# A decoder trunk with expert retrieval: gathered v sums replaced by dense sums for half of the tokens, u and v work in stages

## The edit

The expert part is cut into six stages of 256 gathers: u of pair 1 (with the trunk of pair 2 between), u of pair 2, v of pair 2 (with the trunk of pair 3 between), u of pair 3 (with the trunk of pair 4), u of pair 4, v of pair 4. Pairs 1 and 2 belong to layer 1, pairs 3 and 4 to layer 2. For pairs 1 and 3 no v row is gathered. For every token a dense row of weights over all 128 x 128 experts is made on chip instead: the experts' two key numbers become one-hot matrices (ScalarE makes the first, VectorE the second with the weight in it), TensorE multiplies them, and ScalarE copies the product into an array of 2 x 64 KB per partition. Then the whole v table of the layer (64 MB) is read in order in 64 pieces of 1 MB, and TensorE multiplies each with the dense weights of both blocks. That runs beside the u gathers of pairs 2 and 4. The making of the weights of the first block is spread over the last part of the stage before, that of the second over the first 40 slots.

The array of weights lies over the trunk's buffers, weights and constants, some of which are loaded again; x of the first two blocks is written out and read back. u and v rows share one ring of 12 rows (10 or 6 of them for u). In the v stage with a trunk, VectorE takes 7 of 8 v rows in the trunk's first part (before: every second), and the trunk's phases before the routing take 78% of the slots (before: 124 of 231). In the last stage it takes each fourth row, as before, and the first 18.

```diff
-PAIRS = BLOCKS // 2
-STEPS = DEPTH * PAIRS
-PAIR = 2 * P
-PER_STEP = 2 * SLOTS
-GATHERS = STEPS * PER_STEP
-U_RING, V_RING, DIAG_RING = 6, 6, 5
-LAG = TOPK + 4
-DIAG_LEAD, POOL_LAG = 2, 4
-TRUNK_AT, ROUTE_AT, DONE_AT = LAG + 2, 146, PER_STEP - 3
-def of_vector(t):
-    step, slot = divmod(t, PER_STEP)
-    if step == STEPS - 1:
-        return t % 4 == 3
-    return t % 2 == 1 if TRUNK_AT <= slot + LAG < ROUTE_AT else t % 16 == 15
-BY_VECTOR = [of_vector(t) for t in range(GATHERS)]
+GROUPS = [(0, 0, 2), (0, 2, 2), (1, 0, 2), (1, 2, 2)]
+STEPS = len(GROUPS)
+MOST = 2 * P
+STAGE = 2 * SLOTS
+STAGES = [("u", 0, 1), ("u", 1, None), ("v", 1, 2), ("u", 2, 3), ("u", 3, None), ("v", 3, None)]
+GATHERS = STAGE * len(STAGES)
+DENSE = 2
+FOUR, GROUPS_OF_FOUR = 4, P // 4
+ROWS, DIAG_RING = 12, 5
+BESIDE_HOTS, BESIDE_STREAM, STREAM = 10, 6, 3
+EARLY = 40
+DIAG_LEAD, POOL_LAG = 2, 8
+ALONE = 18
+def beside(n):
+    at = [e for e, (_, _, m) in enumerate(STAGES) if m == n][0]
+    lo, hi = STAGE * at + (2 if STAGES[at][0] == "u" else 8), STAGE * (at + 1) - 16
+    return lo, lo + (hi - lo) * 78 // 100, hi
+def of_vector(e, r):
+    n = STAGES[e][2]
+    if r < ALONE:
+        return True
+    if n is None:
+        return r % 4 == 3
+    return r % 8 != 0 if STAGE * e + r < beside(n)[1] else r % 16 == 15
...
+        gates = [arena[:, (1 - b) * KEYS * P:(2 - b) * KEYS * P].rearrange("p (i t) -> p i t", t=P) for b in range(2)]
+        first_keyT, weightT = sb("first_keyT", [P, P]), arena[:, 2 * KEYS * P:2 * KEYS * P + P]
+        second_keyT = [dots[:, b] for b in range(2)]
+        hots = [rows[:, BESIDE_HOTS + i].rearrange("p (a t k) -> p a t k", a=2, t=FOUR) for i in range(2)]
+        keys_int = rows[:, ROWS - 1, 0:2 * SLOTS].bitcast(u32).rearrange("p (a s) -> p a s", a=2)
+        keys_of = rows[:, ROWS - 1, 2 * SLOTS:4 * SLOTS].rearrange("p (a s) -> p a s", a=2)
...
+        def tensor_dense(pe, d):
+            m = 2 * d
+            for b in range(2):
+                yield f"xt{b}"
+                out = take(pe, f"d{d}.x{b}", f"xe{b}")
+                pe.wait_ge(sig("weights"), PEER_H * (2 * m + b + 1))
+                pe.wait_ge(sig("decoded"), 2 * d + b + 1)
+                for i in range(2):
+                    T.transpose(out[:, blk[i]], keys_of[:, i], ident)
+                full(T.transpose(out[:, blk[2]], wgt[:, b], ident), f"d{d}.x{b}")
+                for i in range(GROUPS_OF_FOUR):
+                    yield f"s{b}.{i}"
+                    at_g = (2 * d + b) * GROUPS_OF_FOUR + i
+                    out = take(pe, f"d{d}.s{b}.{i}", f"w{b}.{i}")
+                    pe.wait_ge(sig("hot1"), at_g + 1)
+                    pe.wait_ge(sig("hot2"), at_g + 1)
+                    for t in range(FOUR):
+                        last = T.matmul(out[:, blk[t]], hots[i % 2][:, 0, t], hots[i % 2][:, 1, t], start=True, stop=True)
+                    full(last, f"d{d}.s{b}.{i}")
+            for j in range(KEYS // 2):
+                yield f"d{j}"
+                if j == 0:
+                    outs = [take(pe, f"d{d}.a{half}", "xa") for half in range(2)]
+                    sums = [[acc[:, 0:512], acc[:, 512:1024]], outs]
+                    for b in range(2):
+                        wait_freed(pe, f"d{d}.s{b}.{GROUPS_OF_FOUR - 1}")
+                    if d:
+                        pe.wait_ge(sig("x_done"), 2 * m)
+                pe.wait_ge(sig(f"stream{j % STREAM}"), 16 * stream_use(d, j))
+                for i in range(2):
+                    key, row = 2 * j + i, rows[:, BESIDE_STREAM + 2 * (j % STREAM) + i]
+                    for b in (1, 0):
+                        for half in range(2):
+                            last = T.matmul(sums[b][half][:, 0:512], gates[b][:, key], row[:, 512 * half:512 * half + 512],
+                                            start=(key == 0), stop=(key == KEYS - 1))
+                            if key == KEYS - 1 and b:
+                                full(last, f"d{d}.a{half}")
+                made(last, "down")
...
+        def scalar_dense(act, d, chain):
+            n = 2 * d + 1
+            for b in range(2):
+                yield f"xe{b}"
+                bank = wait_full(act, f"d{d}.x{b}")
+                if d or b:
+                    act.wait_ge(sig("hot2"), (2 * d + b) * GROUPS_OF_FOUR)
+                S.activation(first_keyT[:], bank[:, 0:P], ACT.Copy)
+                S.activation(second_keyT[b], bank[:, P:2 * P], ACT.Copy)
+                freed(S.activation(weightT, bank[:, 2 * P:3 * P], ACT.Copy), f"d{d}.x{b}")
+                wait_freed(act, f"d{d}.x{b}")
+                for i in range(GROUPS_OF_FOUR + 1):
+                    if i < GROUPS_OF_FOUR:
+                        yield f"h{b}.{i}"
+                        if i >= 2:
+                            wait_full(act, f"d{d}.s{b}.{i - 2}")
+                        hot = hots[i % 2][:, 0]
+                        for t in range(FOUR):
+                            at_t = FOUR * i + t
+                            ins = S.activation(hot[:, t], iota, ACT.Abs, scale=-1.0, bias=first_keyT[:, at_t:at_t + 1])
+                        chain(ins)
+                        made(S.activation(hot, hot, ACT.Relu, scale=-1.0, bias=1.0), "hot1")
+                    if i:
+                        yield f"w{b}.{i - 1}"
+                        if i == 1 and b == 0:
+                            act.wait_ge(sig("spilled"), 16 * (d + 1))
+                            wait_freed(act, f"{n}.n11")
+                        if i == 1 and b == 1:
+                            act.wait_ge(sig("gate"), nth(n, "gate", 1))
+                        bank = wait_full(act, f"d{d}.s{b}.{i - 1}")
+                        four = slice(FOUR * (i - 1), FOUR * i)
+                        freed(S.activation(gates[b][:, :, four].rearrange("p i t -> p t i"), bank[:].rearrange("p (t i) -> p t i", t=FOUR), ACT.Copy),
+                              f"d{d}.s{b}.{i - 1}")
 
...
+        def vector_dense(dve, d, chain):
+            m = 2 * d
+            for b in range(2):
+                yield f"x{b}"
+                if b:
+                    wait_full(dve, f"d{d}.s0.{GROUPS_OF_FOUR - 1}")
+                chosen = idx[:, m % 2, b * SLOTS:(b + 1) * SLOTS]
+                V.tensor_scalar(keys_int[:, 0], chosen, 7, KEYS - 1, ALU.logical_shift_right, ALU.bitwise_and)
+                chain(V.tensor_scalar(keys_int[:, 1], chosen, KEYS - 1, None, ALU.bitwise_and))
+                made(V.tensor_copy(keys_of, keys_int), "decoded")
+                for i in range(GROUPS_OF_FOUR):
+                    yield f"h{b}.{i}"
+                    if i == 0:
+                        wait_freed(dve, f"d{d}.x{b}")
+                    if i >= 2:
+                        wait_full(dve, f"d{d}.s{b}.{i - 2}")
+                    for t in range(FOUR):
+                        at_t = FOUR * i + t
+                        ins = V.tensor_scalar(hots[i % 2][:, 1, t], iota, second_keyT[b][:, at_t:at_t + 1], weightT[:, at_t:at_t + 1],
+                                              ALU.is_equal, ALU.mult)
+                    made(ins, "hot2")
+            yield "xa"
+            dve.wait_ge(sig("x_back"), 16 * (d + 1))
+            wait_down(dve, d, KEYS // 2)
+            halves = [slice(512 * half, 512 * half + 512) for half in range(2)]
+            for half, at_h in enumerate(halves):
+                bank = wait_full(dve, f"d{d}.a{half}")
+                freed(V.tensor_tensor(early_X[:, 1, at_h], bank[:], early_X[:, 1, at_h], ALU.add), f"d{d}.a{half}")
+            for at_h in halves:
+                made(V.tensor_tensor(early_X[:, 0, at_h], acc[:, at_h], early_X[:, 0, at_h], ALU.add), "x_done")
 
...
         def vector_program(dve):
             chain = InOrder(dve, "vector_chain")
+            trunk_run(0, vector_tracks(dve, 0, chain)).all()
+            run = spread = None
+            for s in range(GATHERS):
+                n, d = starts(s)
+                if n is not None:
+                    run = trunk_run(n, vector_tracks(dve, n, chain))
+                if d is not None:
+                    spread = dense_run(d, [vector_dense(dve, d, chain)])
+                if KIND[s] == "u":
+                    u, b, at_s = u_slot(s)
+                    m = b // 2
                     if at_s == 0:
                         dve.wait_ge(sig("rs5"), nth(m, "rs5", 1))
                         dve.wait_ge(sig("gate"), nth(m, "gate", 1))
+                        dve.wait_ge(sig("n2w_in"), 16 * (GROUPS[m][0] + 1))
+                        if u:
+                            dve.wait_ge(sig("u_used"), u)
+                        made(V.scalar_tensor_tensor(h2[:], x_of(b), sm["rs5"][:, b % 2:b % 2 + 1], n2w_wide[:], ALU.mult, ALU.mult), "h2")
                         dve.wait_ge(sig("h2"), b + 1)
+                    row = wait_row(dve, s)
                     if at_s == 0 and b >= 2:
                         dve.wait_ge(sig("gelu"), (b - 1) * PEER_H)
```

(102 more changed lines are left out.)

811 lines of the change are left out of this document (426 added, 385 removed).

## The computation

```python
def block(xb):                                   # 128 tokens
    q = (xb @ w_q).reshape(Tb, PEER_HEADS, 2, half)
    s = jnp.einsum('thpd,pkd->thpk', q, sub_keys).astype(jnp.float32)
    sv, si = lax.top_k(s, PEER_TOPK)             # 8 heads, 2 halves, 16 of 128 keys
    ...
    eidx = i1 * N_KEYS + i2                      # one of 128 x 128 experts
    g = jax.nn.softmax(cv, axis=-1)
    u = u_tab[eidx]                              # 128 experts per token, rows of 1024 floats
    v = v_tab[eidx]
    a = jax.nn.gelu(jnp.einsum('thkd,td->thk', u, xb).astype(jnp.float32), approximate=False)
    return jnp.einsum('thk,thkd->td', (g * a).astype(v.dtype), v)
```

## Baseline

| | before |
|---|---|
| timed runs, median (range) | 3541.8 us (3537.16 to 3546.82) |
| profiled execution, its time and its span | 3523.71 us, 3521.9 us |
| TensorE busy | 2708.9 us (77%) |
| VectorE busy | 2349.4 us (67%) |
| ScalarE busy | 768.8 us (22%) |
| GpSimd busy | 2311.1 us (66%) |
| granted TensorE clock, mean | 0.903 |
| moved by DMA | 1187.53 MB, mean 337 GB/s |
| of it by GpSimd's queue (the gathers) | 1073.87 MB |

### One profiled run, no edit

The page is one execution under the profiler, slowest core; times in us unless marked ns, Lnnn a source line. Parts: engine busy times, 40 slices in busy tenths (PEclk is TensorE's granted clock), DMA queues, the critical chain, the costliest instruction groups (busy, mean ns, idle before and its releaser), DMA issues.

```text
span 3521.9 us, 30404 instructions
## 1 busy us (share of the span) xinstructions
PE 2708.9 (77%) x9120; PEld 1576.4 (45%) x9120; DVE 2349.4 (67%) x5335; ACT 768.8 (22%) x1848; POOL 2311.1 (66%) x2059
## 2 busy tenths in 40 slices
PE   8887079889886689779886689889886666656667
PEld 7676056646442256546442266656442222222222
DVE  1328876786789576785789576786799455555554
ACT  2521113432111123332111123442111111100111
POOL 0000376776777776777787776777777777777776
PEclk9779599899999999889999899889999988898878
DMA  5112499999999999999999999999999999999999
GB/s 187 48 48 96 169 369 411 340 324 393 383 360 353 397 394 410 349 330 396 392 376 363 367 387 410 341 326 390 386 368 348 372 362 375 364 369 368 370 354 338
DMA packets 311313, 1187.53 MB, mean 337 GB/s; under 512 B 34544, under 2 KB 34544, under 8 KB 298352
## 3 DMA queue, kind: packets, MB, share of 16 engines
q0 software_dynamic: 294912, 1073.87, 80.5%
q1 hardware_dynamic: 16240, 111.72, 8.2%
HBM read 1183.36 MB, written 2.10 MB: 337 GB/s over the span
## 4 chain that ended last, share of the span: by engine, by line
POOL 35%; PE 24%; DMA 13%; issue 12%; DVE 6%; another core or an unknown queue 1%; ACT 1%; DVEq 0%; ACTq 0%; POOLq 0%
POOL v_rows L1468 18%; POOL u_rows L1455 18%; DMA v_rows<-expert_v,idx 12%; PE acc L741 12%; PE bank L448 4%; PE bank L457 4%; DVE arena L1030 1%; DVE u_rows L1393 1%; PE bank L620 1%; DMA u_rows<-expert_u,idx 1%; PE bank L439 1%; DVE X L1410 1%; DVE arena L1288 0%; DVE arena L1280 0%
## 5 line engine op out<-in xcount | busy, mean ns | idle before, releaser
L741 PE MATMUL acc<-v_rows,diag 128*128 128x512 f32 x2988 | 1579.6, 665 | 674.5 <-DMA v_rows<-expert_v,idx 559.1
L1393 DVE CUSTOM_DVE_ANT_0 u_rows<-u_rows,h 128x1024 f32<-128x1024 f32 x1024 | 1247.5, 1224 | 697.7 <-DMA u_rows<-expert_u,idx 583.0
L1455 POOL DMA_INDIRECT u_rows<-expert_u,idx x1024 | 1129.4, 1103 | 692.6 <-DVE idx L1357 348.4
L1468 POOL DMA_INDIRECT v_rows<-expert_v,idx x1024 | 1179.3, 1152 | 459.6 <-issue 279.2
L741 PEld LDWEIGHTS acc<-v_rows,diag 128*128 128x128 f32 x2988 | 580.3, 209 | 1505.5 <-issue 1404.7
L1021 ACT ACTIVATE diag<-consts,wgt 128x128 f32<-128x128 f32 x747 | 285.0, 397 | 1186.6 <-PE acc L741 580.3
L448 PE MATMUL bank<-HT,w_ring 128*128 128x256 f32 x1792 | 409.8, 384 | 16.6 <-DVE HT L1030 16.6
L1410 DVE SCALAR_TENSOR_TENSOR X<-v_rows,wgt,X 128x1024 f32<-128x1024 f32 x277 | 355.7, 1284 | 58.9 <-DMA v_rows<-expert_v,idx 51.9
L448 PEld LDWEIGHTS bank<-HT,w_ring 128*128 128x128 f32 x1792 | 344.3, 193 | 98.5 <-issue 54.8
L457 PE MATMUL bank<-w_ring,HT 128*128 128x256 f32 (+1 forms) x1280 | 275.3, 372 | 3.4 <-issue 3.4
L457 PEld LDWEIGHTS bank<-w_ring,HT 128*128 128x128 f32 x1280 | 236.1, 191 | 54.5 <-issue 26.0
(11 more groups left out here) (185 smaller groups left out, 1856.4 us busy)
## 6 DMA issues: line engine op xcount, KB each, us to landing
w_ring<-weights SPq DMA_DIRECT2D x100, 1024.0 KB
u_rows<-expert_u,idx POOLq DMA_INDIRECT x1024
v_rows<-expert_v,idx POOLq DMA_INDIRECT x1024
X<-in_x SPq DMA_DIRECT2D x2, 1024.0 KB, 6.4
out<-X SPq DMA_DIRECT2D x4, 512.0 KB, 6.4
n2w_wide<-parameters SPq DMA_DIRECT2D x2, 512.0 KB
params<-parameters SPq DMA_DIRECT2D x2, 412.0 KB
consts<-constants SPq DMA_DIRECT2D x1, 749.5 KB, 6.3
```

The costliest lines, as they stand in the source:

```text
L741: last = T.matmul(acc[:, at_h], diag[:, i % DIAG_RING], v_rows[:, t % V_RING, at_h], start=(at_t == 0), stop=(t == max(q for q in range(t ...
L1393: made(V.tensor_tensor_reduce(out=rows_u, in0=rows_u, in1=h2[:], scale=1.0, scalar=0.0, op0=ALU.mult, op1=ALU.add, accum_out=dots[:, b % 2 ...
L1455: pool.indirect_dma_start(out=u_rows[:, s % U_RING, :], out_offset=None, in_=u_dram, in_offset=bass.IndirectOffsetOnAxis(ap=idx[:, (n - 1) ...
L1468: pool.indirect_dma_start(out=v_rows[:, t % V_RING, :], out_offset=None, in_=v_dram, in_offset=bass.IndirectOffsetOnAxis(ap=idx[:, t // PE ...
```

## Measured

Run time went up by 1.6%.

The changed kernel takes 3595.13 us (median of 9 runs, 3593.85 to 3601.2) where the kernel before takes 3537.01 us (median of 10 runs, 3522.85 to 3550.35). The ratio is 1.0163 with a 95% interval of 1.0144 to 1.0183: 1.6% slower. The profiled execution has a span of 3594.9 us (3521.9 before).

The account below looks back on a forecast made before the run. DMA was taken to bound the kernel behind the first trunk, VectorE the u stages with a trunk. 424 + 2 x 565 + 2 x 545 + 455 + 373 = 3472, plus 18: 3490; likeliest 3470 us, 8 in 10 between 3350 and 3590.

Parts of the forecast that it names:

- the v stage with a trunk: v of pair 2 beside a trunk: VectorE 220 + 166 us and waits, against 160 MB of DMA; 455 us.
- the two u stages with a trunk: VectorE sets them: 334 + 166 + about 25 us, some 40 us of waits; 565 us each, DMA would need 430.
- the last v stage: Kernel's end, gathers alone: 256 times 1.46 us, 373 us.
- the first trunk: Start of the kernel, runs alone until 424 us; the change leaves it.
- the two u stages with a stream: u gathers beside the read of the v table: 201 MB, 545 us each.
- 134 MB less must be moved, about 365 us at that rate: Behind the first trunk: 512 v gathers (268 MB) go, two v table streams (134 MB) come; about 365 us.
- VectorE takes over here, and most of the gain goes there: u stages with a trunk: VectorE sets 565 us each where DMA would need 430, so most of the gain goes.
- the trunk, taken as what is left: VectorE's trunk work: 166 us for each trunk, the remainder of VectorE's 2349.4 us after the u and v rows.
- the 40 us: u stage with a trunk: VectorE's waits on other engines, some 40 us, as the longest ones show.
- The 18 us added for the timed runs over the span: Whole kernel: some 18 us of timed runs over the span, added to 3472 to give 3490 us.
- The way to a slower kernel that the forecast named: u stages: in-order VectorE trunk and one-hot operations wait, hold up u rows; about 605 us each, kernel near 3,600.

Follow-up runs that it names:

- the staging alone: Changed kernel's u and v stages, but every v row of pairs 1 and 3 gathered too, no dense sums; 3915.34 us, kernel before 3521.57 on that chip.

## Looking back

### Why the prediction was wrong

A faster kernel was forecast, 3470 us with a range of 3350 to 3590; it takes 3595 us, 1.6% more than before. The forecast added up the stages, each by the engine or the bytes that it took for its limit. Its sum of 3472 us became a span of 3594.9: the two u stages with a trunk took 70 us more than was entered, the v stage with a trunk 77 more and the last v stage 7 more, the first trunk 23 less and the two u stages with a stream 8 less.

- **Main cause of the slower kernel.** The change halves the number of gathers beside which a trunk runs, and the DMA engines stand idle for longer: 470 us behind the first trunk, where it was 101. Before, a trunk was spread over 512 gathers, whose transfers take some 740 to 770 us, and added about 43 us to them (784 us for a step with a trunk; the one without took 772 but held some 21 gathers more). In the change it stands in one stage of 256 gathers, some 370 us of transfers. With the same stages, but every v row still gathered and no dense sums, a trunk added 154 to 206 us to its stage, and the kernel took 3915 us (3522 before on that chip). With each trunk over two of these stages, so 512 gathers again, it took 3537 us (3510 before on that chip). The dense sums then take some 320 us off the 3915, which is less than the staging costs (394).
- **"134 MB less must be moved, about 365 us at that rate".** The bytes went (1187.53 to 1058.35 MB). The DMA engines' working time fell by 298 us, but their idle time behind the first trunk rose by 369.
- **"VectorE takes over here, and most of the gain goes there": right in kind, too small in size.** So the forecast had seen most of what a u stage with a trunk costs: it put VectorE's work there at 525 us (334 for the u rows, 166 for the trunk, 25 for the one-hots), added 40 us of waits on other engines and had 565. The stage took 605 and 596 us. The work is 525 us, but that is luck in its terms: 307, 183 and 35. The read-out of a dot product had been added to its row, and the two overlap (in the kernel before, both together keep VectorE busy for 1255.1 us, 1.23 a row, where 1.305 was entered); the trunk, taken as what is left, came out too low by as much. What was mis-sized is the waits: VectorE was idle for 79 and 72 us. In the first of the stages 48 of them were waits for TensorE and ScalarE, and 24 were waits at the u rows, for which nothing was entered; nearly all of these lie in the first 246 us. The view that the 40 us were read from (kernel before, 424 to 1200 us) has some 64 us of waits on other engines when all its lines are added up, and 112 at the u rows; the forecast had kept the longest of the first kind. **The step that failed is to set a stage by the total of one engine and a little more.** The stage has a front in which DMA is nearest to its limit (share 0.92, VectorE 203 of 246 us) and an end in which VectorE is the limit (163 of 165 us, DMA 0.43). VectorE's idle time at the front isn't used at the end, nor DMA's at the end for the front. With VectorE's one-hots cut to a quarter, the stage became 24 us shorter for 25 us of work, which lay at its end; with half of each dot product, 135 us less work took only 38 us off the stage, and only 4 off its first 246 us.
- **The v stage with a trunk: 455 us were forecast, 532 measured.** This is the largest single miss, 77 us, and the same step: the 455 us held VectorE's 386 us of work (405 measured) and waits against 160 MB of DMA, whose working time is indeed about 452 us (0.85 of 532), as if DMA could work throughout. It can't: of its 80 us of idle time 33 lie in the last 117 us, where TensorE, which the forecast left out, is busy for 110 (it keeps all but 5 of the last 68 v rows, 4 recorded matmuls each, beside the routing's projections); some 46 lie in the 260 us before, where no engine is full (TensorE 206, VectorE 191 us). What holds up those 260 us, perhaps the trunk's chain from engine to engine, was not tested; no run changed this stage alone.
- **The stream stages, 545 us, took 540 and 542**, and the last v stage 380 where 373 was said. The bytes were the right measure there, but the fit of the first is in part luck: 368 GB/s had been entered for the whole stage, and it runs at 257 while the weights are made (95 us) and at 405 in the stream (445 us). That TensorE is just as full in the stream (443 of 445 us) had not been seen.
- **The first trunk was entered with 424 us and ends at 401**: the stretch cut at 424 held the first gathers. This error of 23 us hid part of the others. The 18 us added for the timed runs over the span did not show (3595.13 against 3594.9).
- **The way to a slower kernel that the forecast named** (u stages of 605 us, the kernel near 3,600) came close in both numbers, the second by luck: two stages of 605 us add 80 us to 3490, which is 3570. What brought the time to 3595 was mostly the v stage. Its reason, operations that wait for TensorE and ScalarE and hold up the u rows, is part of it: 48 of the 79 us of VectorE's idle time in the first u stage, beside 525 us of plain work.

The Trainium skill's Perfetto Trace Analysis, Optimization Strategy, says that a kernel may have several regimes, each with another most-contended engine, and that interleaving them may then help. The runs agree: 3537 us with each trunk spread over a u stage and a v stage, 3915 us with it in one stage.

Three things stay open. What limits the middle of the v stage with a trunk was said above to be untested. With the staging alone, 3512 us behind the first trunk hold 369 us of DMA idle time, 268 more than before; the other 120 us or so are DMA working time for the same bytes, and no run says why. And whether dense sums could gain with the trunk spread wider wasn't tried: their weights lie over the trunk's buffers, so that no trunk can run beside a stream.

### What to carry to other kernels

Before work of two kinds is pulled apart into stages, ask what each engine has to do in each stretch of a stage, and add up the stretches, each by its own limit; the total of the busiest engine is only a lower bound (VectorE's 525 us against 605 in a u stage with a trunk, DMA's 452 against 532 in the v stage with a trunk). A part with a chain of its own, such as a trunk, is cheap as long as it is thin beside something that has DMA busy anyway (some 43 us over 512 gathers in the kernel before, 46 to 72 with the trunk over two stages), and dear when squeezed (154 to 206 us over 256). Bytes saved are worth their time only in stretches where DMA is what the others wait for.

### What the runs showed of the hardware

- TensorE at full clock needs 0.43 us for each recorded 128x512 float32 matmul (442.75 us for 1024 of them in the first stream, granted clock 0.99), and each such matmul of the program is recorded twice: 512 are written in a stream. So 64 pieces of 1 MB cost it 443 us, about as much as the DMA engines need for the stream and the gathers beside it (445 us at a share of 1.00).
- With the stream beside the gathers the DMA engines moved 394 to 405 GB/s; the stages of gathers alone ran at 358 (the last v stage of the changed kernel) and at 361 to 368 (the staging alone).
- A one-hot matrix of 128x128 costs VectorE 0.28 us in a row of four (four of them take 1.11 us; 128 took 35.4 us in a stage where 25 had been entered) and 0.35 us singly: with one in four made, 128 of them took 44.6 us, and 98 us of VectorE's work went for the 384 left out, where 107 had been expected.
- The read-out of a dot product (0.08 us) overlaps the rows beside it on VectorE: 1024 rows with their read-outs keep it busy for 1255.1 us in the kernel before, where the two groups add up to 1330.8.
- In a stage without any matmul the granted clock of TensorE is 0.50, and while the weights are made it is 0.50 and 0.52, with TensorE busy for 66.5 of 94.7 us and 67.3 of 96.8; in the stream it is 0.99. That is the level of 1.2 GHz against that of 2.4 GHz.
